# Constant products on TensorE while it waits, in a two-layer decoder trunk with eight experts

### What does this kernel compute?

```python
def rms_norm(x, g):
    y = x * lax.rsqrt(jnp.mean(x * x, axis=-1, keepdims=True) + EPS)
    return y * g

def swiglu(h, w1, w3, w2):
    return (jax.nn.silu(h @ w1) * (h @ w3)) @ w2

def moe_ffn(h, w_router, b_router, w1, w3, w2):
    logits = h @ w_router + b_router
    top_val, top_idx = lax.top_k(logits, 2)
    top_w = jax.nn.softmax(top_val, axis=-1)
    combine = jnp.sum(jax.nn.one_hot(top_idx, 8) * top_w[..., None], axis=1)
    y = 0
    for e in range(8):
        y = y + combine[:, e:e + 1] * swiglu(h, w1[e], w3[e], w2[e])
    return y

for i in range(2):
    h = rms_norm(x, g_mix[i])
    proj = h @ w_in[i]            # 1024 x 6404, split into the branches' inputs and gates
    ys = [s5(...), forgetting_attention(...), conformer_conv(...), stick_breaking(...)]
    merged = sum(sigmoid(gate[n]) * (ys[n] @ w_branch[i, n]) for n in range(4))
    x = x + merged @ w_out[i]
    h = rms_norm(x, g_ffn[i])
    x = x + (swiglu(h, ...) if i % 2 == 0 else moe_ffn(h, ...))
```

### What does the change do?

Two helpers issue products whose result nobody reads: `keep_busy` multiplies the fp32r tile `masks` (128 columns as weights, 384 as moving data), `keep_busy_early` the identity by itself in float32. They are called before and after the first transposes, at the other three norms, twice in the router, and twice in the last expert's `finish`. The banks named, 7 and 3, hold nothing at these places. No wait and no other instruction is changed.

```diff
--- before.py
+++ after.py
@@ -1749,10 +1749,26 @@
                             ins.then_inc(last_rows, 1)
                 return ins, s
 
+            def keep_busy(to, n):
+
+                for _ in range(n):
+                    pe.matmul(bank[to][:, 0:3 * P], masks[:, 0:P], masks[:, :], start=True, stop=True)
+
+            def keep_busy_early(n):
+
+                for _ in range(n):
+                    pe.matmul(bank[7][:, 0:P], ident, ident, start=True, stop=True)
+
             pe.wait_ge(ident_loaded, 16)
             for l in range(2):
                 U = Units(BASE[l])
+                if l == 0:
+                    keep_busy_early(5)
+                else:
+                    keep_busy(3, 10)
                 turn_normed(2 * l, 0)
+                if l == 0:
+                    keep_busy_early(5)
 
                 def project(u):
 
@@ -2026,6 +2042,7 @@
                         ins, s = last_wide_rows(U, 29 + i, 2 * i, hT, 0, free)
                     ins.then_inc(used[s], 1)
 
+                keep_busy(7, 11)
                 turn_normed(2 * l + 1, FFN_TURN_BANK[l])
                 if l == 0:
                     def hidden(u, j, c, odd, which):
@@ -2195,11 +2213,16 @@
             def finish(n, p, free):
                 g = n * NCH + NCH - 1
                 turn_back(n, free)
+                if n == NE - 1:
+                    keep_busy(3, 20)
                 down(g, p, False, True)
+                if n == NE - 1:
+                    keep_busy(3, 9)
                 for i in range(4):
                     spread_rows(n, i, free + 1, END_BANK[i])
 
 
+            keep_busy(7, 6)
             pe.wait_ge(h_low, NB)
             for i in range(4):
                 gather(i, i, None, FIRST_BANK[i])
```

### What did one profiled run look like?

The page is one execution under the profiler, slowest core; times in us unless marked ns, Lnnn a source line. Parts: engine busy times, 40 slices in busy tenths (PEclk is TensorE's granted clock), DMA queues, the critical chain, the costliest instruction groups (busy, mean ns, idle before and its releaser), DMA issues.

```text
span 1529.5 us, 20633 instructions
## 1 busy us (share of the span) xinstructions
PE 1467.4 (96%) x7624; PEld 1222.7 (80%) x7624; DVE 1267.4 (83%) x1538; ACT 919.8 (60%) x941; POOL 8.5 (1%) x28
## 2 busy tenths in 40 slices
PE   7999988999999999998999999999999999999995
PEld 6977766999988977776788888888888888788784
DVE  7989986776456978966889999898899999989883
ACT  6654534534435745444777777777777777777771
POOL 0000000000000000000000000000000000000000
PEclk9999999999999999998999999999999999999997
DMA  8453354455554534444899999999999999999981
GB/s 266 150 165 111 110 192 138 139 193 192 179 180 137 166 114 133 140 163 165 307 375 358 349 364 345 350 351 354 355 342 363 362 344 362 357 355 359 355 302 53
DMA packets 106310, 385.86 MB, mean 252 GB/s; under 512 B 6272, under 2 KB 48512, under 8 KB 72448
## 3 DMA queue, kind: packets, MB, share of 16 engines
q1 hardware_dynamic: 106240, 384.92, 70.8%
HBM read 383.84 MB, written 1.05 MB: 252 GB/s over the span
## 4 chain that ended last, share of the span: by engine, by line
PE 78%; DVE 16%; ACT 3%; issue 2%; DMA 0%; POOL 0%; SPq 0%; DVEq 0%; POOLq 0%; ACTq 0%
PE bank L1637 24%; PE bank L1639 24%; PE bank L1638 24%; DVE low L1128 4%; DVE ca L1200 2%; PE bank L2150 1%; PE bank L2097 1%; PE bank L1826 1%; PE bank L2129 1%; DVE bu L1105 1%; DVE H L1260 1%; DVE tmp L1083 1%; ACT high L539 1%; ACT H L558 0%; DMA raw<-w_in_dram 0%
## 5 line engine op out<-in xcount | busy, mean ns | idle before, releaser
L539 ACT ACTIVATE high<-raw 128x2048 fp32r<-128x2048 f32 x99 | 189.6, 1915 | 298.0 <-PE bank L1639 293.5
L1132 DVE TENSOR_TENSOR low<-raw,high 128x2048 fp32r<-128x2048 f32 x132 | 302.2, 2292 | 41.8 <-ACT high L547 40.4
L1132 DVE TENSOR_TENSOR low<-raw_odd,high 128x2048 fp32r<-128x2048 f32 x132 | 302.0, 2292 | 40.6 <-ACT high L547 39.5
L1637 PE MATMUL bank<-high,hT_hi 128*128 128x512 f32 (+1 forms) x864 | 326.9, 378 | 4.1 <-DVE H L1260 2.2
L1639 PE MATMUL bank<-low,hT_hi 128*128 128x512 f32 (+1 forms) x864 | 318.4, 369 | 0.0
L1638 PE MATMUL bank<-high,hT_lo 128*128 128x512 f32 (+1 forms) x864 | 318.3, 368 | 0.0
L1128 DVE TENSOR_TENSOR low<-raw,high 128x2048 fp32r<-128x2048 f32 x99 | 226.5, 2288 | 99.9 <-ACT high L539 99.4
L547 ACT ACTIVATE high<-raw 128x2048 fp32r<-128x2048 f32 x132 | 252.2, 1914 | 34.5 <-PE bank L1639 34.5
L547 ACT ACTIVATE high<-raw_odd 128x2048 fp32r<-128x2048 f32 x132 | 252.1, 1914 | 27.5 <-PE bank L1639 27.4
L1637 PE MATMUL bank<-high,ys_hi 128*128 128x512 f32 x504 | 201.4, 400 | 5.4 <-DVE low L1132 4.5
L1639 PE MATMUL bank<-low,ys_hi 128*128 128x512 f32 x504 | 199.8, 396 | 0.0
(11 more groups left out here) (286 smaller groups left out, 1778.6 us busy)
## 6 DMA issues: line engine op xcount, KB each, us to landing
raw<-moe_w_dram SPq DMA_DIRECT2D x132, 1024.0 KB, 4.9
raw_odd<-moe_w_dram SPq DMA_DIRECT2D x132, 1024.0 KB, 5.0
raw<-w_in_dram SPq DMA_DIRECT2D x50, 1024.0 KB, 5.3
raw<-ffn_w_dram SPq DMA_DIRECT2D x33, 1024.0 KB, 5.3
raw<-w_branch_dram SPq DMA_DIRECT2D x8, 1024.0 KB, 4.9
raw<-w_out_dram SPq DMA_DIRECT2D x8, 1024.0 KB, 4.9
X<-x_dram SPq DMA_DIRECT2D x2, 512.0 KB, 4.2
out_dram<-X SPq DMA_DIRECT2D x4, 256.0 KB, 3.3
```

What stands on the lines that cost most here:

```text
L539: act.activation(high[:, s, :], raw[:, s, :], ACT.Copy).then_inc(hi_ready[s], 1)
L1132: tt(low[:, kind, :], (raw, raw_odd)[odd][:, kind, :], high[:, kind, :].bitcast(F32), ALU.subtract).then_inc(moe_lo[kind], 1)
L1637: pe.matmul(dst, w[0], m[0], start=start, stop=False, skip_group_check=True)
```

### How fast was the old version?

| | before |
|---|---|
| time, median of 3 runs | 1529.7 us |
| the profiled execution's own time | 1531.78 us |
| its span | 1529.5 us |
| mean granted TensorE clock | 0.984 |
| TensorE matmul busy | 1467.4 us (96%), 7624 matmuls |
| VectorE busy | 1267.4 us (83%) |
| ScalarE busy | 919.8 us (60%) |
| share of the chain that ended last | TensorE 78%, VectorE 16%, ScalarE 3%, issue 2% |
| DMA | 385.86 MB, mean 252 GB/s |

### What was expected?

TensorE was taken to run at about half speed for about 3 us after waits on the path. Gains of 1.4, 0.5, 0.9, 0.7 and 0.6 us, together 4.1 off 1529.7, gave 1525.6 us, range 1522.8 to 1529.0.

### Faster or slower?

Change in run time: -0.18%.

| | before | with the change |
|---|---|---|
| time, median of 20 runs each | 1530.28 us | 1527.51 us |
| range | 1529.14 to 1532.8 | 1525.47 to 1529.73 |
| ratio, 95% interval | | 0.9982 (0.9975 to 0.9989) |
| the profiled execution's own time | 1531.78 us | 1527.3 us |
| its span | 1529.5 us | 1525.1 us |

The change is worth 2.8 us by the medians; the interval goes from 1.7 us (0.9989) to 3.8 us (0.9975). The two profiled executions differ by 4.4 us of span. That is more than the medians say, since the execution traced of before lies 1.5 us above its median.

A forecast was written before the change was run, and what follows sets the result against it.

The forecast's parts named there:

- That the fillers fit into their waits: At the waits: 20 fillers take about 3.5 of 4.47 us at the end, 9 take 1.6 of 2.01 us; no overrun.
- The forecast slower side: At three norms and router: clock already low, 11 fillers take 3.5 us in 2.4 us waits, about 1534 us; slower: 0.04.
- The last down product: Last expert's end: 3.1 us at half speed from 1507 lose about 1.4 us of work, which the fillers were to save.
- The router: Gathers go from 6.63 to 3.8 us, but the first expert product waits for VectorE's hT_lo: 0.9 of 2.8 us gained.
- The router's own norm: Norm ahead of the router: gain taken at 0, since VectorE's splits end last there.
- The two norms: Norms with clocks 0.71 and 0.57 over 4 us, first products paced by hT_lo: about 0.7 and 0.6 us gained.
- The start: Kernel start: gain taken at 0, since the chain runs there through ScalarE's splits.
- the term of 0.5 us for the first group of spreading products: Kernel end: of 16 slow spreading products taking 3.69 us, only the first four are exposed, worth 0.5 us.
- the view that VectorE's additions end the kernel: Kernel end: VectorE's eight additions take 3.37 us anyway, so only the first group of spreading products is exposed.
- a gain of over 0.2%: Whole kernel: faster by over 0.2% was given a chance of 0.71, within 0.2% 0.25.

### Why was the prediction right, and where it was not?

The main cause of the measured 2.8 us (1530.28 to 1527.51 us) is that TensorE's clock stays at its full level of 2.4 GHz behind four waits on the critical path, where it fell to 1.2 GHz before: ahead of the dense layer, ahead of layer 1's mixing, ahead of the expert gathers and ahead of the last down product. With the same added products (the fillers) cut to 16 columns the kernel took 1530.17 us against 1530.06 us of the kernel before beside it, ratio 1.0001 (0.9992 to 1.001), with clocks of 0.57 and 0.50 behind the norms again: nothing was left of the gain. The Trainium skill says in "TensorE: Matmul & The Clock Gate", Part 1, that the lower clock is the default and that activity of the array releases it; the traces agree, with 1.00 granted in those stretches once full-width products run in the waits.

- That the fillers fit into their waits was right. The 20 at the end took 3.72 us (3.5 forecast) and left 1.00 us; at the norms ahead of the dense and the expert layer 11 took 2.08 us and left 0.51 us. The forecast slower side, fillers at half clock that overrun, needed a clock already low when they start, and it wasn't: the granted clock is 1.00 from 262 to 266 us, where the first 11 of them run 0.19 us apart, right behind dense products. With 40 in place of 20 they did overrun: the last down product came 2.2 us later, and the time was 1530.11 us against 1530.84 us of the kernel before beside it, a ratio of 0.9994 in place of the change's 0.9982.
- The last down product, put at 1.4 us, gave 1.41 us in the two traces. The kernel with the fillers in the last expert alone took 1528.8 against 1530.06 us, ratio 0.9992 (0.9984 to 1.0001).
- The router, put at 0.9 of the 2.8 us by which the gathers were to speed up (they went from 6.63 to 4.06 us, 2.6 us), gave 0.86 us over norm and router together (26.15 to 25.29 us). Most of the rest became a new wait of 1.42 us for `hT_lo`, the low parts of the gathered rows, which VectorE starts at the same time after the gathers' start as before. The router's own norm, put at 0, gave nothing: from the first addition to the gathers it is 16.67 us before and 16.70 us after.
- The two norms, put at 0.7 and 0.6 us, gave 0.59 us (194.68 to 194.09 us up to the dense layer's end) and 0.62 us (242.1 to 241.5 us up to the end of layer 1's mixing). The second is there in full early on: the second weight tile is split 13.81 us into that stretch before and 13.18 us after. These sizes are those of one execution. With the norm fillers left out, and those of the last expert kept, that split came 13.59 us in, and with all fillers cut to 16 columns 15.07 us, so the same wait cost 0.63, 0.41 and 1.89 us in three traces. The start, put at 0, gave nothing: the first products came 0.12 us apart and not 0.21, but VectorE's chain of work reached the convolution at 45.16 us and not 44.90. The first ten fillers stand around the first transposes, and the first five even ran over, since they wait for the identity until 6.90 us: the transposes began 1.08 us after the scaling and not 0.64 us, off the path.
- The step that failed is the term of 0.5 us for the first group of spreading products, the 16 at the very end that put the last expert's rows back over the tokens, and with it the view that VectorE's additions end the kernel. The products did speed up, from 3.69 to 2.17 us, and the additions began sooner, but TensorE's queue had by then gone on to three branches over code for spilled tokens that is not run. They last 14.2 us before and 14.5 us after, and they set the end: in seven traces, with the products at 2.16 to 3.69 us, the time from their start to the end of the span less the branches' own is 1.7 to 1.8 us. With the three branches put behind one the kernel took 1521.28 us against 1530.84 us of the kernel before beside it. So the term is worth 0 here; what slow spreading products cost once the branches are out of the way was not measured.

Without that term the sum is 3.6 us, and the two traces show 0.59 + 0.62 + 0.86 + 1.40 = 3.5 us in these stretches. The 4.4 us between the spans has 1.1 us more from the first 262 us, where the ten early fillers gained nothing: there the clock fell at 86 us in one trace and not in the other (over eight traces this stretch varies from 259.7 to 262.4 us). So the forecast of 4.1 us and 1525.6 us was too good against the measured 2.8 us, inside its range but with too much trust in a gain of over 0.2%: it came to 0.18%. Of the gap, 0.5 us is the spreading term. For the rest, the fillers at the norms and in the router without those of the end timed at 0.5 us (ratio 0.9997, 0.9988 to 1.0006), where their trace shows 2.1 us. The forecast and these 2.1 us rest on what the waits cost in the one execution traced of before, and by the three traces above that cost differs. Low stretches at other waits come and go too, by 1.3 to 1.6 us per execution. Whether these cover the gap isn't settled.

### What carries over to other kernels?

Filler products are worth only the slow work on the critical path right behind the wait, here 0.6 to 1.4 us a place, and only while they end before the wait does; count how much of a faster group the next engine in line will let through (0.9 of 2.6 us in the router). Before crediting a gain at the end of a kernel, look at every queue's own last instructions, branches over unused code included: moving three TensorE branches behind one took the ratio from 0.9982 to 0.9944, twice the gain of the whole change.

### What did the runs show of the hardware?

A wait of the same length lets the clock fall in one execution and not in the next. In the kernel before, the chain that ended last, in order of time, shows two groups of products for the convolution branch with 24 wide ones between them (start, us, what):

```profile
85.82 1.18 PE bank L1901 x4
94.02 0.86 PE bank L1901 x4
```

After, behind a wait of 2.27 us in place of 2.22 us:

```profile
86.07 1.13 PE bank L1917 x4
92.67 0.86 PE bank L1917 x4
```

That is 8.2 us against 6.6 us for the same work, at a clock of 0.50 against 1.00 from 88 to 90 us. Two more kernels differ from the change at its very end alone, one without the fillers in the last expert and one without the last 9 of them. They waited 2.27 us there too and were slow again (8.2 us). The experts' stretch shows the same: it is 777.3 us in five traces and 778.6 or 778.7 us in three. Those three kernels (the last expert's fillers alone, without the last 9, one branch) have no edit near it in common. In each, the clock is at its lower level early in that stretch (0.50 to 0.52 over 3 us, from 729, 728 and 726 us); in the kernel after it is 1.00 from 724 to 732 us. The Trainium skill, "TensorE: Matmul & The Clock Gate", Part 1, calls the number of slow products variable from run to run for the same kernel; these traces agree, with 1.6 us at stake at one wait.

A branch over unused code took 3.4 to 5.8 us on TensorE, where three are on its queue in the kernel before (4.0, 4.8 and 5.4 us), and 56 ns each on VectorE. One branch over the code of all three took 3.35 us, so here the time did not grow with the length of the skipped code. The Trainium skill says in "Runtime: NRT & Kernel Launch", Instruction fetch mechanics, that a taken branch to code that isn't in the engine's instruction memory yet has to wait for its fetch. The durations agree with that, and the two instruction queues moved 0.11 and 0.02 MB from 1510 us on in the kernel before. No run took the code away to prove it.
